# Adding expert results into four sums per token in DRAM, in place of storing eight rows per token

## The chip, the cores and the metric

The kernel runs on one core of one Trainium2 chip. The metric is the device time of one execution in microseconds (us). PE is TensorE (the matrix engine; PEld is its weight load), DVE is VectorE, ACT is ScalarE, POOL is GpSimd and SP is SyncE, which in this kernel only issues DMAs. The core has 16 DMA engines, which carry all of its transfers, whichever engine issued them.

## The reference, cut to what matters

One encoder layer over 512 tokens of width 1024. The first half (input projection, a recurrent branch, differential attention, output projection, layer norm) is untouched by the change. The second half is a mixture of 64 experts, of which each token takes 8:

```python
    _, eidx = lax.top_k(sel, TOP_K)                 # 8 of 64 experts for each token
    w = jnp.take_along_axis(s, eidx, axis=-1)
    w = w / jnp.sum(w, axis=-1, keepdims=True) * ROUTED_SCALE
    ...
        hg = jnp.einsum('nd,edf->nef', tk, we_gate).astype(jnp.float32)
        hu = jnp.einsum('nd,edf->nef', tk, we_up).astype(jnp.float32)
        act = (jax.nn.silu(hg) * hu * gk[..., None]).astype(tk.dtype)
        return jnp.einsum('nef,efd->nd', act, we_down).astype(jnp.float32)
    ...
        ffn = _moe(u, ...)                          # routed + shared expert
        x = _layer_norm(ALPHA * x.astype(jnp.float32) + g2[:, None, :] * ffn, ln2_g[l], ln2_b[l]).astype(dtype)
```

So the output row of a token needs the sum of its eight expert results, plus the shared expert, plus the residual, and then a layer norm.

## The kernel before

The program is written by hand for each engine: every engine runs its own list in order, and semaphores tie the lists together. There is no scheduler; the order on each queue is the order of the code.

**Expert stage.** After routing, the tokens are sorted into *items*. An item has two halves (`h` = 0, 1) of 64 slots each; a half belongs to one expert. An expert with more than 64 tokens takes several halves, and one with few leaves slots empty. There are 52 items (26 pairs, `par` = 0, 1 alternating); the 64 experts' weights are loaded once each, 1 MB each for gate, up and down, into rings of four slots (`gu`, in which gate and up are halves, and `down`). SP issues these loads in `load_gu` and `load_down` (lines 605 to 628). Each load first waits until its ring slot has been read by the copies into `gu_use` and `down_use` (`gu_first`, `gu_second`, `down_taken`), and until the load before it of the same kind has landed. The next expert's gate and up are issued before the present one's down.

For each item the engines do this. POOL gathers the token rows from DRAM (`gather`, L772, an indirect DMA from `u_rows` into `x_rows`). DVE copies gate weights into `gu_use` (L2174), and ACT copies up weights (L1516) and down weights (L1509). PE multiplies (`gate_up`, L1181; `project_down`, L1206). DVE then scales the result into `y_item` and works out the row numbers `y_index` (`result_out`, L2202 and L2206), and POOL scatters the 128 rows into DRAM (`scatter`, L781, an indirect DMA into `y_rows`). Rows of empty slots get a number out of bounds and are not written. `y_rows` has eight rows per token (`T * TOPK` rows of 4 KB); a result of a token goes to the row whose rank among the token's experts it has. That rank comes from a table (`table`, `COLUMNS` = 7 numbers for each token and expert: two that give the token's row, two that give the result's row, of which one is filled by a running count over the experts, L2070, and three for the weight in bf16 parts). `pick_slots` (L1159) brings the columns to the item's slots with a small matmul, and `token_index` and `token_weight` read them from PSUM. A scatter is waited for where its `y_item` buffer is written again, two items later (`y_scattered` in `result_out`). The results of the last two items are not scattered: PE adds them straight from `y_item` at the end (`sum_last`, L1266).

Earlier in the program, during the branch projections, SP fills all of `y_rows` with zeros in eight stores of 2 MB (L553).

**End of the program.** For each of four tiles of 128 tokens, the eight rows of a token must be summed. SP loads them back in eight loads of 2 MB (L673), two for each tile, into four buffers `y_all`; the last four loads wait until a buffer has been read (`rest_read`, `rows_summed`). Of a tile's eight rows, PE adds three (`BY_PE`) by multiplying with the identity (`sum_rows`, L1258) into a PSUM bank, together with the last two items (L1266) and, for the last two tiles, the shared expert (`sum_shared`, L1252). DVE adds the other five into `x1` (`add_first`, L2288 and L2290, and `add_rest`, L2300), then adds the PSUM sum (`sum_in`, L2312), and ACT, POOL and DVE do the layer norm. The result is stored by SP (L680, L683).

Of the kernel before, what the change touches and what calls it, by code (L numbers as in the profile page):

```python
# [35 lines left out]
BY_PE = 3  # L36
# [20 lines left out]
COLUMNS = 7  # L57
# [64 lines left out]
def hybrid_block(nc, x, c, w_ada, b_ada, w_in, conv_w, conv_b, lru_w_a, lru_b_a, lru_w_i, lru_b_i, lru_lambda,  # L122
# [3 lines left out]
    with ctx:  # L126
# [13 lines left out]
        y_rows = nc.dram_tensor("y_rows", [T * TOPK, D], F32, kind="Internal").ap()  # L140
# [100 lines left out]
        token_y = at("token_y", 5.78125, [P, NT])  # L241
# [25 lines left out]
        hi_y = at("hi_y", 200.59375, [P, NT])  # L267
# [31 lines left out]
        y_all = [at(f"y_all{s}", 38 + 16 * s, [P, TOPK // 2, D]) for s in range(4)]  # L299
# [66 lines left out]
        rows_summed, rest_read = sem("rows_summed"), sem("rest_read")  # L366
# [142 lines left out]
        def _(sp):  # L509
# [18 lines left out]
            for n, (kind, b) in enumerate(BLOCKS):  # L528
# [134 lines left out]
            for n in range(2 * NT):  # L663
                if n == 3:
# [3 lines left out]
                if n >= 4:  # L668
                    sp.wait_ge(rest_read, n - 3)
                if n in (4, 6):  # L670
                    sp.wait_ge(rows_summed, n // 2 - 1)
                results = y_rows[n // 2 * P * TOPK:(n // 2 + 1) * P * TOPK, :].rearrange("(p k) d -> p k d", k=TOPK)
                sp.dma_start(y_all[n % 4][:, :, :], results[:, n % 2 * TOPK // 2:(n % 2 + 1) * TOPK // 2, :]  # L673
                             ).then_inc(y_in[n % 4], 16)
                if n == 3:
# [12 lines left out]
        def _(pool):  # L688
# [57 lines left out]
            pool.wait_ge(rows_zeroed, 16 * 2 * NT)  # L746
# [5 lines left out]
            nc.gpsimd.tensor_tensor(rest[:, :, :], weight[:, :, :], table[:, :, :, 4], ALU.subtract).then_inc(rest_ready, 1)  # L752
            pool.wait_ge(part_ready, 3)
            pool.wait_ge(rest_ready, 2)
            nc.gpsimd.tensor_tensor(table[:, :, :, 6], rest[:, :, :], table[:, :, :, 5], ALU.subtract).then_inc(rest_ready, 1)
# [8 lines left out]
            pool.reg_mov(last_result, T * TOPK - 1)  # L764
# [11 lines left out]
            def scatter(item):  # L776
# [3 lines left out]
                pool.reg_alu(last_result, last_result, T * TOPK - 1, ALU.min)  # L780
# [45 lines left out]
        def _(pe):  # L826
# [428 lines left out]
            def sum_rows(t, half):  # L1255
                o, cols = sums(t, half)
                for k in range(BY_PE):
                    last = nc.tensor.matmul(o, ident[:, :], y_all[2 * t % 4][:, k, cols], start=(t < EARLY and k == 0),  # L1258
                                            stop=False)
                if half:  # L1260
                    last.then_inc(rows_summed, 1)
# [10 lines left out]
            for t in range(NT):  # L1272
                if t == 3:
                    sum_shared(3)
                pe.wait_ge(y_in[2 * t % 4], 16 * (2 * t // 4 + 1))
# [9 lines left out]
        def _(act):  # L1285
# [210 lines left out]
            nc.scalar.activation(table[:, :, :, 4], weight[:, :, :], ACT.Copy).then_inc(part_ready, 1)  # L1496
            act.wait_ge(rest_ready, 2)
            nc.scalar.activation(table[:, :, :, 5], rest[:, :, :], ACT.Copy).then_inc(part_ready, 1)
# [90 lines left out]
        def _(dve):  # L1589
# [254 lines left out]
            def merge_first(m):  # L1844
# [4 lines left out]
                if m == KD - 2:  # L1849
                    dve.wait_ge(rows_zeroed, 16 * 2 * NT)  # L1850
# [58 lines left out]
            def token_parts():  # L1909
# [8 lines left out]
                V.tensor_scalar(hi_y[:, :], token_hi[:, :], float(PART * TOPK), -float(SKIP), ALU.mult, ALU.add)  # L1918
                link(V.scalar_tensor_tensor(out=token_lo[:, :], in0=token_hi[:, :], scalar=-float(PART), in1=token_f[:, :],
                                            op0=ALU.mult, op1=ALU.add))  # L1920
                V.tensor_scalar(token_y[:, :], token_lo[:, :], float(TOPK), -1.0, ALU.mult, ALU.add)
# [147 lines left out]
            for t in range(NT):  # L2069
                V.tensor_tensor_scan(out=table[:, t, :, 3], data0=ones_e, data1=chosen[:, t, :], initial=token_y[:, t:t + 1],  # L2070
# [322 lines left out]
```

## Time and profile before

| | |
|---|---|
| time, median of 3 runs | 1310.91 us (1310.37 to 1313.33) |
| the profiled execution: time, span | 1311.36 us, 1309.6 us |
| PE busy in the span | 1258.1 us, 96% |
| DVE, ACT, POOL busy | 64%, 56%, 15% |
| expert stage: from the second item on | 646 to 1258 us |
| end: sums, layer norm, store | 1258 to 1309.6 us |
| DMA moved | 353.67 MB, of which HBM written 47.21 MB |

A program run on one core gives one profiled execution; all times inside the program below are from it, counted from the start of its span. The time of an execution is 1.8 us longer than its span. The share of busy time of an engine says little by itself: what counts is which wait ends last in a stage.

### The profile page before, as it was taken

The numbers are of one execution on the slowest core, as the hardware profiler recorded it, in microseconds if no ns is written. First come the engines' busy times: TensorE is split into PE (matmuls) and PEld (weight loads), VectorE is DVE, ScalarE is ACT, GpSimd is POOL, SyncE is SP. The second block draws the span as 40 slices with busy tenths as digits, with TensorE's granted clock in tenths as the row PEclk, the third lists the DMA queues.
The fourth block names the chain that finished last, engine by engine and source line by source line (L and its number), as shares of the span: only waits on it lengthen the run. The fifth ranks groups of instructions, "written<-read, shape, count | busy, mean of one in ns | idle before, by whom it ended". The sixth has DMA issues, their size and how long they took to land.

```text
span 1309.6 us, 22538 instructions
## 1 busy us (share of the span) xinstructions
PE 1258.1 (96%) x6185; PEld 717.5 (55%) x6185; DVE 836.7 (64%) x1769; ACT 730.6 (56%) x956; POOL 191.3 (15%) x373
## 2 busy tenths in 40 slices
PE   2899999999999999999999999999999999999996
PEld 2678788886777788875433333333333333333332
DVE  5746868576878665798555555555565555555578
ACT  3437353334454432212577777777777777777711
POOL 1000000000010100132122122122221221222100
PEclk9899999999999999999999999999999999999998
DMA  8722356649943281545789999999999999998395
GB/s 323 238 70 97 120 170 225 225 135 283 205 162 77 97 292 39 170 170 217 277 310 378 343 394 409 378 396 402 393 367 403 384 404 387 399 406 322 116 378 239
DMA packets 111442, 353.67 MB, mean 270 GB/s; under 512 B 20478, under 2 KB 59511, under 8 KB 85794
## 3 DMA queue, kind: packets, MB, share of 16 engines
q1 hardware_dynamic: 92482, 303.05, 62.7%
q0 software_dynamic: 18912, 50.01, 10.4%
q8 instruction: 27, 0.44, 0.2%
q14 instruction: 21, 0.17, 0.0%
HBM read 326.08 MB, written 47.21 MB: 285 GB/s over the span
## 4 chain that ended last, share of the span: by engine, by line
PE 84%; DVE 9%; DMA 4%; issue 1%; ACT 1%; POOL 0%; SPq 0%; DVEq 0%; ACTq 0%; POOLq 0%
PE bank L1181 27%; PE bank L1206 13%; PE bank L878 10%; PE bank L880 9%; PE bank L879 9%; PE bank L1168 4%; DMA y_all<-y_rows 3%; PE bank L1191 2%; PE bank L944 2%; DVE acc_first L1643 1%; PE bank L968 1%; PE bank L1070 1%; PE bank L955 1%; DVE stats L1988 1%; DVE x L2300 1%
## 5 line engine op out<-in xcount | busy, mean ns | idle before, releaser
L1181 PE MATMUL bank<-gu_use,x_t 128*64 128x512 f32 x1664 | 368.5, 595 | 0.0
L1516 ACT ACTIVATE gu_use<-gu 128x1024 f32 x208 | 209.1, 1058 | 52.7 <-PE bank L1181 33.3
L1181 PEld LDWEIGHTS bank<-gu_use,x_t 128*64 128x64 f32 x1664 | 114.9, 137 | 216.4 <-issue 216.2
L1509 ACT ACTIVATE down_use<-down 128x2048 f32 x103 | 190.9, 1901 | 0.0
L1206 PE MATMUL bank<-down_use,act_t 128*64 128x512 f32 x832 | 187.4, 592 | 0.0
L878 PE MATMUL bank<-h_hi,w_lo 128*128 128x512 f32 x448 | 184.5, 412 | 2.9 <-DVE h_lo L1665 2.2
L880 PE MATMUL bank<-h_hi,w_hi 128*128 128x512 f32 x448 | 176.2, 393 | 0.0
L879 PE MATMUL bank<-h_lo,w_hi 128*128 128x512 f32 x448 | 176.0, 393 | 0.0
L2174 DVE COPY gu_use<-gu 128x1024 f32 x208 | 133.1, 690 | 53.7 <-PE bank L1181 33.4
L1660 DVE TENSOR_TENSOR w_lo<-stream,w_hi 128x1024 fp32r<-128x1024 f32 x72 | 87.9, 1221 | 101.1 <-ACT w_hi L1296 101.0
L2140 DVE TENSOR_TENSOR pick<-slot_id,places 128x512 bf16<-128x512 f32 x53 | 36.7, 692 | 145.4 <-POOL columns L793 145.4
L1206 PEld LDWEIGHTS bank<-down_use,act_t 128*64 128x64 f32 x832 | 59.7, 137 | 119.0 <-issue 119.0
L772 POOL DMA_INDIRECT x_rows<-u_rows,row_index x52 | 53.7, 1032 | 431.0 <-DVE row_index L2152 241.9
L878 PEld LDWEIGHTS bank<-h_hi,w_lo 128*128 128x128 f32 x448 | 84.9, 190 | 28.1 <-issue 7.7
L880 PEld LDWEIGHTS bank<-h_hi,w_hi 128*128 128x128 f32 x448 | 84.9, 190 | 18.7
L879 PEld LDWEIGHTS bank<-h_lo,w_hi 128*128 128x128 f32 x448 | 85.1, 190 | 17.5 <-issue 1.7
L1296 ACT ACTIVATE w_hi<-stream 128x1024 fp32r<-128x1024 f32 x72 | 75.9, 1055 | 30.4 <-PE bank L880 25.8
L2206 DVE TENSOR_TENSOR y_item<-bank,g_row 128x512 f32<-128x512 f32 x104 | 66.9, 685 | 5.3 <-PE bank L1206 4.5
L2152 DVE TENSOR_SCALAR row_index<-bank 64x1 int32<-64x1 f32 x104 | 23.4, 225 | 63.5 <-PE bank L1159 61.1
L1533 ACT ACTIVATE x_t<-bank 128x512 f32<-128x512 f32 x104 | 56.2, 598 | 4.1 <-PE bank L1168 4.1
L781 POOL DMA_INDIRECT y_rows<-y_item,y_index x50 | 50.2, 1005 | 43.3 <-issue 33.2
L1168 PE MATMUL bank<-ident,x_rows 128*128 128x128 f32 x416 | 55.6, 277 | 0.2 <-ACT x_t L1533 0.2
(323 smaller groups left out, 1655.5 us busy)
## 6 DMA issues: line engine op xcount, KB each, us to landing
gu<-in_we_gate SPq DMA_DIRECT2D x64, 1024.0 KB
gu<-in_we_up SPq DMA_DIRECT2D x64, 1024.0 KB
down<-in_we_down SPq DMA_DIRECT2D x64, 1024.0 KB
stream<-in_w_in SPq DMA_DIRECT2D x28, 1024.0 KB, 7.3
ada_w<-in_w_ada POOLq DMA_DIRECT2D x8, 2048.0 KB, 9.5
y_rows<-zeros SPq DMA_DIRECT2D x8, 2048.0 KB, 16.0
y_all<-y_rows SPq DMA_DIRECT2D x8, 2048.0 KB, 15.5
ada_first<-in_w_ada SPq DMA_DIRECT2D x16, 512.0 KB, 10.8
```

Source lines behind the costliest of these rows:

```text
L878: nc.tensor.matmul(o, w_lo[s][:, k, :], hi[:, k, :], start=(k == 0), stop=False)
L879: nc.tensor.matmul(o, w_hi[s][:, k, :], lo[:, k, :], start=False, stop=False)
L880: last = nc.tensor.matmul(o, w_hi[s][:, k, :], hi[:, k, :], start=False, stop=(k == KD - 1))
L1168: last = nc.tensor.transpose(bank[2 + k // 4][:, k % 4 * P:(k % 4 + 1) * P], x_rows[item.par][:, k * P:(k + 1) * P], ident[:, :])
L1181: last = nc.tensor.matmul(bank[item.par][rows, :], x_t[:, k, rows], gu_use[h][:, :, k, :], start=(k == 0), stop=(k == KD - 1))
L1206: last = nc.tensor.matmul(bank[5 + half][rows, :], act_t[:, f, rows], down_use[h][:, f, cols], start=(f == 0), stop=(f == FE - 1))
L1296: nc.scalar.activation(w_hi[n % 2][:, :, :], stream_of(group), ACT.Copy).then_inc(whi_ready, 1)
L1509: nc.scalar.activation(down_use[h][:, :, :], down[:, bass.ds(slot, 1), :, :].rearrange("p o k n -> p (o k) n"), ACT.Copy).then_inc(down_ta ...
L1516: return nc.scalar.activation(gu_use[h][:, 1, ks, :], gu[:, bass.ds(slot, 1), 1, ks, :].rearrange("p o k n -> p (o k) n"), ACT.Copy)
L1660: V.tensor_tensor(w_lo[n % 2][:, :, :], stream_of(group), w_hi[n % 2][:, :, :].bitcast(F32), ALU.subtract).then_inc(wlo_ready, 1)
L2174: return V.tensor_copy(gu_use[h][:, 0, ks, :], gu[:, bass.ds(slot, 1), 0, ks, :].rearrange("p o k n -> p (o k) n"))
L2206: last = V.tensor_tensor(y_item[item.par][:, cols], bank[5 + half][:, :], g2_row[:, cols], ALU.mult)
```

## The change

The scatters add their rows to what is in DRAM (`compute_op=ALU.add`) in place of storing them. `y_rows` has four rows per token (`SUMS`) in place of eight, one for each combination of item parity and half; so two rows added to the same sum come from items of one parity, and the wait on `y_scattered` in `result_out` stands between them. The row number is now worked out from the token number alone, separately for the two halves of an item. With that the table loses two of its seven columns and the running counts that fill one of them. The zero stores are four in place of eight. At the end one load of 2 MB for each tile brings its four rows, each into a buffer of its own; PE adds two of them and DVE two.

```diff
-BY_PE = 3
+BY_PE = 2
+SUMS = 4
-COLUMNS = 7
+COLUMNS = 5
...
-        y_rows = nc.dram_tensor("y_rows", [T * TOPK, D], F32, kind="Internal").ap()
+        y_rows = nc.dram_tensor("y_rows", [T * SUMS, D], F32, kind="Internal").ap()
...
-        y_all = [at(f"y_all{s}", 38 + 16 * s, [P, TOPK // 2, D]) for s in range(4)]
+        y_all = [at(f"y_all{s}", 38 + 16 * s, [P, SUMS, D]) for s in range(NT)]
...
-                if kind in ("gr", "pr"):
+                if kind in ("gr", "pr") and b < SUMS // 2:
                     part = 2 * b + (kind == "pr")
                     sp.wait_ge(zeros_ready, 1)
...
                 pool.indirect_dma_start(out=y_rows, in_=y_item[item.par][:, :], in_offset=None,
                                         out_offset=bass.IndirectOffsetOnAxis(ap=y_index[item.par][:, 0:1], axis=0),
-                                        bounds_check=last_result, oob_is_err=False
+                                        bounds_check=last_result, oob_is_err=False, compute_op=ALU.add
                                         ).then_inc(y_scattered[item.par], 16)
...
                 for k in range(BY_PE):
-                    last = nc.tensor.matmul(o, ident[:, :], y_all[2 * t % 4][:, k, cols], start=(t < EARLY and k == 0),
-                                            stop=False)
+                    nc.tensor.matmul(o, ident[:, :], y_all[t][:, k, cols], start=(t < EARLY and k == 0), stop=False)
...
-                    for n, part in enumerate((token_hi, token_lo, hi_y)):
+                    for n, part in enumerate((token_hi, token_lo)):
                         last = V.tensor_scalar(table[:, t, :, n], ones[:, 0:NE], part[:, t:t + 1], None, ALU.mult)
...
-            for t in range(NT):
-                V.tensor_tensor_scan(out=table[:, t, :, 3], data0=ones_e, data1=chosen[:, t, :], initial=token_y[:, t:t + 1],
-                                     op0=ALU.mult, op1=ALU.add)
...
-                V.tensor_scalar(y_index[item.par][:, :], kept[item.par][:, :], float(SKIP), None, ALU.add)
+                for h in range(2):
+                    rows = slice(h * HP, (h + 1) * HP)
+                    V.tensor_scalar(y_index[item.par][rows, :], kept[item.par][rows, :], float(SUMS),
+                                    float(SKIP * SUMS + 2 * item.par + h), ALU.mult, ALU.add)
...
+            def add_rows(t):
                 rows = x1[:, t, :]
+                dve.wait_ge(y_in[t], 16)
+                for k in range(BY_PE, SUMS):
+                    if t >= EARLY and k == BY_PE:
+                        link(V.scalar_tensor_tensor(out=rows, in0=rows, scalar=ALPHA, in1=y_all[t][:, k, :], op0=ALU.mult,
+                                                    op1=ALU.add))
+                    else:
+                        link(V.tensor_tensor(rows, rows, y_all[t][:, k, :], ALU.add))
...
-            add_first(0)
-            add_rest(0, 0, TOPK // 2)
+            add_rows(0)
             for t in range(NT - 1):
                 sum_in(t)
-                add_first(t + 1)
-                add_rest(t + 1, 0, 2)
+                add_rows(t + 1)
                 variance(t)
-                add_rest(t + 1, 2, TOPK // 2)
```

**SP's queue at the end of the program.** `y_all_…` are the buffers into which a tile's rows are loaded, `ln2g_row` and `ln2b_row` the rows of the last norm. Before:

```order
L673 DMA y_all_218<-y_rows 128x4096 [waits y_scattered1,route_ready,y_scattered0]
L673 DMA y_all_219<-y_rows 128x4096
L673 DMA y_all_220<-y_rows 128x4096
L673 DMA y_all_221<-y_rows 128x4096 [waits route_ready,gu_half]
L676 DMA ln2g_row<-in_ln_g 128x1024
L677 DMA ln2b_row<-in_ln_b 128x1024
L673 DMA y_all_218<-y_rows 128x4096 [waits rows_summed,rest_read]
L673 DMA y_all_219<-y_rows 128x4096 [waits rest_read]
L673 DMA y_all_220<-y_rows 128x4096 [waits rows_summed,rest_read]
L673 DMA y_all_221<-y_rows 128x4096 [waits rest_read]
```

With the change:

```order
L666 DMA y_all_216<-y_rows 128x4096 [waits y_scattered1,route_ready,y_scattered0]
L666 DMA y_all_217<-y_rows 128x4096
L669 DMA ln2g_row<-in_ln_g 128x1024
L670 DMA ln2b_row<-in_ln_b 128x1024
L666 DMA y_all_218<-y_rows 128x4096
L666 DMA y_all_219<-y_rows 128x4096 [waits route_ready,gu_half]
```

Four loads went, with the waits on buffers that had to be read first, and the two rows of the norm moved ahead of the third tile's load.

**PE's list for the last tile of tokens**, after the third tile's sums. Before:

```order
L1252 MATMUL bank<-shared_down,shared_act_t 128x512 [waits sums_read]
L1252 MATMUL bank<-shared_down,shared_act_t 128x512 x3
L1258 MATMUL bank<-y_all_220,ident 128x512 [waits y_in2]
L1258 MATMUL bank<-y_all_220,ident 128x512 x5
L1266 MATMUL bank<-y_item_191,spot_228 128x512
```

With the change:

```order
L1245 MATMUL bank<-shared_down,shared_act_t 128x512 [waits sums_read]
L1245 MATMUL bank<-shared_down,shared_act_t 128x512 x3
L1251 MATMUL bank<-y_all_219,ident 128x512 [waits y_in3]
L1251 MATMUL bank<-y_all_219,ident 128x512 x3
L1256 MATMUL bank<-y_item_189,spot_226 128x512
```

Each tile's sum over the loaded rows is four matmuls in place of six (each is two instructions in the trace), and the tile waits for a load of its own.

**DVE's list for the second tile of tokens** (`x` is `x1`; `tail_sums` holds the norm's sums). Before:

```order
L2288 TENSOR_TENSOR x_68<-x_68,y_all_220 128x1024 [waits y_in2]
L2300 TENSOR_TENSOR x_68<-x_68,y_all_221 128x1024 [waits y_in3,rest_read]
L2300 TENSOR_TENSOR x_68<-x_68,y_all_221 128x1024 [waits dve_step]
L2323 TENSOR_SCALAR rstd<-tail_sums 128x1 [waits squares_out,dve_step]
L2300 TENSOR_TENSOR x_68<-x_68,y_all_221 128x1024 [waits y_in3]
L2300 TENSOR_TENSOR x_68<-x_68,y_all_221 128x1024 [waits dve_step]
L2335 SCALAR_TENSOR_TENSOR x_68<-x_68,tail_sums,ln2g_row 128x512 [waits ln2_in,rest_read]
```

With the change:

```order
L2279 TENSOR_TENSOR x_68<-x_68,y_all_217 128x1024 [waits y_in1]
L2279 TENSOR_TENSOR x_68<-x_68,y_all_217 128x1024 [waits dve_step]
L2297 TENSOR_SCALAR rstd<-tail_sums 128x1 [waits squares_out,dve_step]
L2309 SCALAR_TENSOR_TENSOR x_68<-x_68,tail_sums,ln2g_row 128x512 [waits ln2_in]
L2309 SCALAR_TENSOR_TENSOR x_68<-x_68,tail_sums,ln2g_row 128x512
```

Two additions of 128x1024 are left of five, and none stands between the tile's variance and its norm.

## Rows read from the trace of the kernel before

**Rows 1.** Stretches: length; PE, PEld, DVE, ACT, POOL busy (instructions); clock, DMA share, GB/s.

```profile
646.00:700.00 54.00, 54.00 (x282) 20.74 (x282) 28.99 (x72) 43.80 (x47) 12.24 (x29) 1.00 0.83 314
700.00:1100.00 400.00, 400.00 (x2088) 155.93 (x2086) 225.38 (x575) 310.42 (x338) 88.06 (x199) 1.00 0.99 391
1100.00:1210.00 110.00, 110.00 (x574) 42.66 (x572) 60.22 (x153) 85.23 (x93) 25.03 (x56) 1.00 0.93 374
760.00:950.00 190.00, 190.00 (x992) 73.99 (x990) 106.66 (x272) 147.83 (x160) 42.30 (x96) 1.00 1.00 398
```

**Rows 2.** What SP's queue waited for, 760 to 950 us (total, times, longest).

```profile
SPq L464 <- DMA gu<-in_we_up: 42.8, 19, 3.3
...
SPq L617 <- DVE gu_use L2174: 1.7, 1, 1.7
```

**Rows 3.** Timeline around the last expert's load: start, duration, idle before and its releaser.

```profile
1203.63 0.34 SPq L619 DMA_DIRECT2D gu<-in_we_up  x1
...
1209.84 2.00 ACT L1516 ACTIVATE gu_use<-gu 128x1024 f32 x2 [0.78 <-DMA gu<-in_we_up]
```

**Rows 4.** Timeline of the end: SP, PE and DVE.

```profile
1246.63 1.85 SPq L673 DMA_DIRECT2D y_all<-y_rows  x4
...
1258.33 5.42 PE L1258 MATMUL bank<-y_all,ident 128*128 128x512 f32 x12
...
1263.59 3.60 PE L1266 MATMUL bank<-y_item,spot 128*128 128x512 f32 x8
...
1267.02 5.31 PE L1258 MATMUL bank<-y_all,ident 128*128 128x512 f32 x12
...
1269.26 2.48 DVE L2300 TENSOR_TENSOR x<-x,y_all 128x1024 f32<-128x1024 f32 x2 [0.21 <-DMA y_all<-y_rows]
...
1277.02 5.42 PE L1258 MATMUL bank<-y_all,ident 128*128 128x512 f32 x12 [1.25 <-DMA y_all<-y_rows]
...
1285.70 3.60 PE L1252 MATMUL bank<-shared_down,shared_act_t 128*128 128x512 f32 x8
...
1294.29 3.60 PE L1266 MATMUL bank<-y_item,spot 128*128 128x512 f32 x8
...
1297.64 0.69 DVE L2312 TENSOR_TENSOR x<-x,bank 128x512 f32<-128x512 f32 x1
...
1300.41 0.21 DVE L1601 BATCH_NORM_AGGREGATE moments<-stats 128x2 f32<-128x12 f32 x1
```

**Rows 5.** The stretch in which the rows of `y_all` come in, as in rows 1.

```profile
1250.00:1290.00 40.00, 38.75 (x103) 16.13 (x100) 32.93 (x48) 6.96 (x10) 2.94 (x2) 1.00 1.00 424
```

**Rows 6.** The DMA queue that POOL issues to: packets, MB, share of 16 engines.

```profile
q0 software_dynamic: 18912, 50.01, 10.4%
```

**Rows 7.** DMA issues: count, KB of each, median us from issue to landing.

```profile
ada_w<-in_w_ada POOLq DMA_DIRECT2D x8, 2048.0 KB, 9.5
...
x_rows<-u_rows,row_index POOLq DMA_INDIRECT x52, 8.4
y_rows<-y_item,y_index POOLq DMA_INDIRECT x50, 10.0
```

**Rows 8.** Timeline of two items in the middle of the expert stage.

```profile
908.05 0.15 DVE L2202 TENSOR_SCALAR y_index<-kept 128x1 int32<-128x1 f32 x1
...
908.38 7.09 PE L1181 MATMUL bank<-gu_use,x_t 128*64 128x512 f32 x32
...
910.37 1.00 POOL L781 DMA_INDIRECT y_rows<-y_item,y_index  x1 [0.54 <-issue]
...
920.28 7.09 PE L1181 MATMUL bank<-gu_use,x_t 128*64 128x512 f32 x32
```

**Rows 9.** DVE in the routing stage, around the running counts.

```profile
603.59 1.22 DVE L2070 TENSOR_TENSOR_SCAN table<-ones,token_y,chosen 128x64 bf16<-128x64 f32 x4
605.52 0.23 DVE L2076 TENSOR_SCALAR one_int<-bank 128x64 int32<-128x64 f32 x1 [0.71 <-PE bank L1093]
```

**Rows 10.** PE's largest wait from 280 to 470 us (total, times, longest).

```profile
PE bank L878 <- issue: 1.8, 1, 1.8
```

More of the change, by code:

```diff
@@ L662, in _ @@
             sp.wait_ge(route_ready, 1)
-            for n in range(2 * NT):
-                if n == 3:
+            for t in range(NT):
+                if t == 3:
                     sp.wait_ge(gu_half, pairs * 4)
                     sp.wait_ge(route_ready, 1)
[L668 to L675, printed above, removed]
+                sp.dma_start(y_all[t][:, :, :], y_rows[t * P * SUMS:(t + 1) * P * SUMS, :].rearrange("(p k) d -> p k d", k=SUMS)
+                             ).then_inc(y_in[t], 16)
+                if t == 1:
                     sp.dma_start(ln2g_row[:, :], ln2_g.partition_broadcast(P)).then_inc(ln2_in, 16)
@@ L763, in _ @@
             pool.reg_mov(last_row, T - 1)
-            pool.reg_mov(last_result, T * TOPK - 1)
+            pool.reg_mov(last_result, T * SUMS - 1)
             def gather(item):
@@ L1495, in _ @@
             act.wait_ge(weight_ready, 2)
-            nc.scalar.activation(table[:, :, :, 4], weight[:, :, :], ACT.Copy).then_inc(part_ready, 1)
+            nc.scalar.activation(table[:, :, :, 2], weight[:, :, :], ACT.Copy).then_inc(part_ready, 1)
             act.wait_ge(rest_ready, 2)
-            nc.scalar.activation(table[:, :, :, 5], rest[:, :, :], ACT.Copy).then_inc(part_ready, 1)
+            nc.scalar.activation(table[:, :, :, 3], rest[:, :, :], ACT.Copy).then_inc(part_ready, 1)
             slot_reg = act.alloc_register("slot")
@@ L2161, in token_weight @@
                     rows, col = slice(h * HP, (h + 1) * HP), COLUMNS * h
[L2162 to L2165 removed]
+                    V.tensor_scalar(picked[item.par][rows, 0:1], bank[7][rows, col:col + 1],
+                                    bank[7][rows, col + 1:col + 2], None, ALU.add)
+                    last = V.tensor_scalar(picked[item.par][rows, 1:2], bank[7][rows, col + 2:col + 3],
+                                           bank[7][rows, col + 3:col + 4], bank[7][rows, col + 4:col + 5], ALU.add, ALU.add)
                 last.then_inc(slots_read, 1)
@@ L2281, in _ @@
             result_out(last_item)
-            def add_first(t):
+            def add_rows(t):
                 rows = x1[:, t, :]
-                dve.wait_ge(y_in[2 * t % 4], 16 * (2 * t // 4 + 1))
-                if t < EARLY:
-                    last = V.tensor_tensor(rows, rows, y_all[2 * t % 4][:, BY_PE, :], ALU.add)
-                else:
-                    last = V.scalar_tensor_tensor(out=rows, in0=rows, scalar=ALPHA, in1=y_all[2 * t % 4][:, BY_PE, :],
-                                                  op0=ALU.mult, op1=ALU.add)
-                last.then_inc(rest_read, 1)
-                dve.wait_ge(rest_read, 2 * t + 1)
-            def add_rest(t, first, last_k):
-                rows = x1[:, t, :]
-                dve.wait_ge(y_in[2 * t % 4 + 1], 16 * (2 * t // 4 + 1))
-                for k in range(first, last_k):
-                    last = V.tensor_tensor(rows, rows, y_all[2 * t % 4 + 1][:, k, :], ALU.add)
-                    if k < TOPK // 2 - 1:
-                        link(last)
-                if last_k == TOPK // 2:
-                    last.then_inc(rest_read, 1)
-                    dve.wait_ge(rest_read, 2 * t + 2)
+                dve.wait_ge(y_in[t], 16)
[5 more added lines that the diff above has]
+                        link(V.tensor_tensor(rows, rows, y_all[t][:, k, :], ALU.add))
             def sum_in(t):
```

23 lines of the change are left out of this document (6 added, 17 removed).

## The prediction

> **What bounds the kernel now.** I read the stretches first [rows 1]. In the expert stage PE is busy in all of every stretch, 400.00 of 400.00 us in the longest. One item takes 11.9 us, the distance between the two starts of L1181 [rows 8], and 52 items make the stage. So PE sets the end, but the same rows show a second resource at its limit: the DMA share is 0.99 over 700 to 1100 us, and 1.00 at 398 GB/s over 760 to 950 us. Next I read what SP's queue waited for in those 190 us [rows 2]: 42.8 us for an earlier load of up weights to land, and only 1.7 us for DVE to free a ring slot. So there the weight stream runs as fast as the DMA engines let it, not as fast as the ring allows. The third view is the end of that stream [rows 3]: the last expert's up weights, issued at 1203.63, are what ACT's copy at 1209.84 had waited for, by 0.78 us. The stream arrives with no lead left even at its end. PE and the DMA engines are both nearly full, and anything that lengthens the stream reaches PE.
>
> The end of the program [rows 4, 5] is another stage: between 1250 and 1290 us the eight loads of `y_all` keep the engines at 1.00 and 424 GB/s, PE waits for them once (1.25 us at 1277.02) and DVE's additions finish just as PE does.
>
> **The change, the end of the program.** After it PE has, from 1258.33 on, four tiles of 8 instructions over loaded rows (two rows, two halves, each in two passes) and 8 over the last items, and 8 for the shared expert in tile 4: nine groups of 8. Groups of 8 that follow each other start 3.43 us apart (1263.59 to 1267.02), and the last one drains in 3.60 [rows 4]. 9 × 3.43 = 30.9 and 0.2 of drain, so PE ends near 1289.4 where it ended at 1294.29 + 3.60 = 1297.9. What feeds it: 8.4 MB of rows and 1 MB for the norm at 424 GB/s are 22 us; issued from 1246.63 they are in by about 1271, and tile 4's rows are needed at about 1282. In the kernel before, four loads issued at the same time were in at 1269.26, where DVE's wait for one ends [rows 4]. DVE has two additions of 1.24 us per tile in place of five (2.48 for two), so it is idle when PE delivers; before, it took the first half of the last sum only at 1297.64, though PE had it ready over a microsecond earlier. After PE's end two halves' work remain for it as one: 0.69 for the sum and 0.69 for the statistics, so the aggregate that started at 1300.41 starts near 1290.9. From there everything is as it was. **Gain 9.5 us.** If the last adding scatters land later than the stores did, the first loads start later; the first 2 MB need 5 us of transfer and PE wants them 11.7 us after the issue, which covers some 5 us of that.
>
> **The change, the scatters.** The price of an added row is nowhere in this trace. Sizes first: the software queue moved 50.01 MB [rows 6]; 8 × 2.10 MB were `ada_w` [rows 7], and the other 33.2 MB are 52 gathers and 50 scatters of the same kind of rows, so the scatters moved about 16.3 MB. An add must get the old row from DRAM before it can write the new one. From below the price is nothing (the old row comes beside the new one, at no cost to the engine); I exclude a gain, since no byte is saved. The nearest row for a read of scattered 4 KB rows is the gather, which lands in 8.4 us where the scatter takes 10.0 [rows 7]; an add priced as a scatter and a gather together moves 16.3 MB more. From above I take two more transfers per row, 32.6 MB, for an engine that also waits between read and write. I choose one more transfer, since reading the old row is the one thing that must be done. At the stage's own 398 GB/s that is 16.3 / 0.398 = 41 us of all 16 engines.
>
> Of these 41 us part falls into DMA time that was idle: 17% of 54 us, 1% of 400 and 7% of 110 [rows 1], that is 9.2 + 4.0 + 7.7 = 20.9 us up to 1210, where the last load is wanted. A late stream finds its ring slots free, so I let it use all of that; the rest, 41 − 21 = **20 us, is time by which the last loads come late, and PE waits for it.** If bunching keeps the stream from using the early idle time it is 29; with the slack that a copy has before PE (one item ahead, some 2 us) it is 18.
>
> The Trainium skill has a rule against the change here (Collectives: The Full Stack, The bandwidth ceiling): a reducing transfer runs at about half the rate of a copying one, 32.35 against 62.28 GB/s, not because the add costs cycles but because it reads two sources through the same read ring. By that the price would be 0.93 of a further copy, 38 us of engine time, and the sum would be 3 us lower; no run here shows an add yet.
>
> **Edits with no price.** The running counts (1.22 us, L2070) lie before a wait of 0.71 us for PE's ranks [rows 9]; without them DVE waits 1.9 us and nothing moves. Four zero stores less, 8.4 MB: PE's largest wait in that part of the program is 1.8 us and not for a load [rows 10], so nobody waits for what they shared the engines with; if somebody did, it would be a gain of those 1.8 us at most. The narrower table takes 4 of 14 columns from four small matmuls per item; at 7.09 / 32 us for 512 columns [rows 8] that is some 7 ns an item, 0.4 us in all, left out. The row number takes a second DVE instruction of 0.15 us [rows 8] in an engine busy 225 of 400 us [rows 1]; what queues behind it is the scaling into `y_item`, for which PE's `project_down` waits only after the 7.09 us of the next `gate_up`. All together: nothing. `result_out` also waits on `y_scattered`: a scatter issued at 910.37 must have landed at 908.05 + 2 × 11.9 = 931.9, 21.5 us later [rows 8], and it lands in 10.0, so an add may take twice as long before DVE stops there.
>
> **The sum.** The profiled execution took 1311.36 us, 0.45 above the median. 1311.4 − 9.5 + 20 = 1321.9, or 1321.5 against the median.
>
> **Rivals.**
> *The engines have room (faster).* At the end of this same trace they move 424 GB/s [rows 5], so the 398 at share 1.00 may not be a ceiling: the share counts a packet as busy while it waits. From 646 to 1210 us they moved 54 × 0.314 + 400 × 0.391 + 110 × 0.374 = 214.5 MB [rows 1]; with 16.3 more, 230.8 MB at 424 GB/s take 544 of these 564 us. Then PE never waits and the time is 1311.4 − 9.5 = 1301.9. Its place is SP's waits for landings, and it decides where the added engine time stays under 21 + 9.5 = 30 us, three quarters of a second transfer per row. The same holds if the add is cheap. For it: the gap between 398 and 424. Against it: 190 us in a row at 398 with SP always waiting for a landing, and indirect rows mixed in there and not at the end. The Trainium skill gives a copy of 16 MB at 425 GB/s and a ceiling of 435 (DMA: Bandwidth & Descriptors, Where 436 GB/s comes from); rows 5 agree, rows 1 do not reach it.
> *The add costs two transfers or more (much slower).* 82 us of engine time leave 61 that PE waits: 1363; halfway, 41 and 1342. Against it: nothing but that the rows give no sign of it. Past 21.5 us of landing the wait in `result_out` would come on top.
> *The change doesn't shorten the end.* If late adds hold the first loads back by 8 us, PE starts about 3 us later: the gain is 6.5, the forecast 1325. I count it into the forecast's own range.
>
> **How the numbers follow.** The forecast (PE waits 10 to 31 us, 1312 to 1333): 0.42. Room in the engines, 1300 to 1308: 0.33. Between the two, 1308 to 1313: 0.08. Dearer adds, above 1333: 0.17. About 0.2% (2.6 us) is what a measurement of this kernel can tell from no change. Faster 0.33, within 0.2% 0.09, slower 0.58. The range reaches from the first rival's end to half of the dear case, 1300 to 1340, and leaves out some 0.14; the forecast's own is 1312 to 1333.
>
> **What will show it.** Right: PE idle of 10 to 31 us between 646 and 1260, ended by `gu_use` or `down_use` copies that wait for loads; DMA share 1.00 to the last load, issued 15 to 30 us later than 1203; scatters' landing a few us over 10.0; PE's last tile 9.5 us nearer to its first. Wrong: items still 11.9 us apart to the end (the engines had room), or SP waiting for ring slots as before; or DVE stopping in `result_out`, which would mean that landing, not bandwidth, is the price.

## The result, and the profile after

The changed kernel takes **1336.67 us** (median of 4 runs, 1334.52 to 1340.57), the kernel before, in runs beside it, 1311.68. The ratio is 1.0183, with a 95% interval of 1.0161 to 1.0205: 25 us slower, where 10.6 were forecast. The profiled execution has a span of 1332.8 us, 23.2 more than before. Three stretches make these 23.2. The expert stage, from the first `gate_up` to the first matmul of the end, took 1258.33 − 632.46 = 625.9 us and now takes 1290.29 − 631.46 = 658.8: **+33.0**. The end took 1309.6 − 1258.33 = 51.3 and takes 1332.8 − 1290.29 = 42.5: **−8.8**. And the stage starts 1.0 us earlier.

The lines of the change have moved: `gate_up` is L1174, `project_down` L1199, `scatter` L774, the copies into `gu_use` L1506 (ACT, up) and L2158 (DVE, gate). The stretches of the kernel after (length; PE, PEld, DVE, ACT, POOL busy; clock, DMA share, GB/s), against [rows 1]:

```profile
646.00:700.00 54.00, 54.00 (x280) 20.67 (x278) 29.60 (x76) 42.82 (x46) 14.05 (x29) 1.00 0.88 319
700.00:1100.00 400.00, 384.81 (x1971) 149.98 (x1968) 216.61 (x572) 293.53 (x318) 103.68 (x192) 0.98 1.00 363
1100.00:1210.00 110.00, 103.54 (x518) 39.83 (x516) 57.48 (x149) 75.64 (x83) 26.44 (x52) 0.97 1.00 361
760.00:950.00 190.00, 175.89 (x896) 69.24 (x892) 100.18 (x267) 132.88 (x146) 46.03 (x85) 0.96 0.99 359
1210.00:1236.00 26.00, 26.00 (x138) 9.89 (x134) 15.80 (x44) 21.29 (x25) 6.50 (x12) 1.00 1.01 372
```

PE is no longer busy throughout: 15.2 us are missing in the longest stretch and 6.5 in the one after it. The DMA share is 1.00 in both, so 1100 to 1210 us, which had idle DMA time before (0.93), has none now. Yet in the first stretch it only rose from 0.83 to 0.88. And at share 1.00 the engines are counted at 363 GB/s where they had 391 at 0.99.

What kept PE waiting is one step away from it, at the copies. What ACT and DVE waited for from 640 to 1290 us of the kernel after (total, times, longest):

```profile
ACT gu_use L1506 <- DMA gu<-in_we_up: 55.9, 20, 9.2
...
DVE gu_use L2158 <- DMA gu<-in_we_gate: 20.3, 19, 7.7
```

The same two in the kernel before, 640 to 1240 us:

```profile
ACT gu_use L1516 <- DMA gu<-in_we_up: 14.8, 16, 2.9
...
DVE gu_use L2174 <- DMA gu<-in_we_gate: 9.0, 14, 1.3
```

Not one of the largest waits in the stage is DVE's for a scatter that had not landed. The queue that POOL issues to moved the same bytes in the same packets as in [rows 6], with more of the engines' time, and the scatters landed 1.4 us later than in [rows 7] (DMA queues and issues of the kernel after):

```profile
q0 software_dynamic: 18912, 50.02, 13.6%
...
x_rows<-u_rows,row_index POOLq DMA_INDIRECT x52, 8.4
y_rows<-y_item,y_index POOLq DMA_INDIRECT x50, 11.4
```

13.6% of 1332.8 us are 181.3 us of all 16 engines, against 10.4% of 1309.6, 136.2: **45.1 us more**. (The shares are given to 0.1%, so such a time is good to some 0.7 us and a difference of two to 1.3.) The other large queue did not pay: with 16.8 MB less to move, it fell from 62.7% (821.1 us) to 57.8% (770.4), and it has 771.2 in the first experiment below, which moves the same bytes without adds.

One stall, in order of time (start, duration, idle before and its releaser), shows the whole mechanism:

```profile
788.12 7.09 PE L1174 MATMUL bank<-gu_use,x_t 128*64 128x512 f32 x32
...
802.03 1.90 DVE L2158 COPY gu_use<-gu 128x1024 f32 x3 [7.69 <-DMA gu<-in_we_gate]
...
804.76 1.06 ACT L1506 ACTIVATE gu_use<-gu 128x1024 f32 x1 [9.20 <-DMA gu<-in_we_up]
...
806.74 0.70 PE L1184 MATMUL bank<-ident,acted 128*128 128x128 f32 x2 [8.10 <-DVE acted L2175]
...
809.73 7.35 PE L1174 MATMUL bank<-gu_use,x_t 128*64 128x512 f32 x32
```

Items start 11.9 us apart; these two are 21.6 apart, 9.7 lost at once, because a gate load and an up load had not landed. (PE's wait is put down to DVE's `acted`. That waited for ACT's `silu`, which stood behind the late up copy in ACT's list and started at 805.72.) Adding up what the starts of L1174 lie apart beyond 11.9 us, ten places of 0.9 to 9.7 us make 32.5 of the 33.0. Around such a place the clock falls as well:

```profile
798.00:810.00 12.00, 3.69 (x20) 2.34 (x18) 4.06 (x13) 5.24 (x8) 0.00 (x0) 0.73 0.87 322
```

PE had nothing to do from 798.6 to 806.7 us; from 804 to 810 us its granted clock is 0.50, the lower of its two levels, 1.2 GHz (0.73 is the mean of the 12 us). So not all of the 33.0 us is idle time. The whole stage, before and after:

```profile
632.46:1258.33 625.87, 625.08 (x3223) 242.49 (x3220) 346.68 (x878) 473.88 (x513) 132.18 (x300) 1.00 0.92 363
...
631.46:1290.29 658.83, 636.39 (x3223) 246.79 (x3221) 354.36 (x930) 473.21 (x513) 162.52 (x300) 0.98 0.95 344
```

PE was idle for 22.4 us (658.83 − 636.39) against 0.8, which is 21.6 of the 33.0. The other 11.3 us are the same 3223 matmuls, busy longer: at three of the ten places (0.9, 1.7 and 1.9 us) PE does not stop at all and is only slower, at mean clocks of 0.93, 0.87 and 0.86, right behind a stall. How much of the 11.3 us PE would otherwise have waited for the late stream, no run separates.

The end of the program, against [rows 3, 4]:

```profile
1238.11 0.34 SPq L617 DMA_DIRECT2D gu<-in_we_up  x1
...
1279.76 0.81 SPq L666 DMA_DIRECT2D y_all<-y_rows  x2
...
1281.86 0.98 SPq L666 DMA_DIRECT2D y_all<-y_rows  x2
...
1290.29 3.70 PE L1251 MATMUL bank<-y_all,ident 128*128 128x512 f32 x8
...
1293.83 3.60 PE L1256 MATMUL bank<-y_item,spot 128*128 128x512 f32 x8
...
1297.26 3.60 PE L1251 MATMUL bank<-y_all,ident 128*128 128x512 f32 x8
...
1317.86 3.60 PE L1256 MATMUL bank<-y_item,spot 128*128 128x512 f32 x8
...
1322.94 0.21 DVE L1591 BATCH_NORM_AGGREGATE moments<-stats 128x2 f32<-128x12 f32 x1
```

The last up load is issued 34.5 us later than before. The nine groups of PE start 3.45 us apart on average ((1317.86 − 1290.29) / 8), none waits for a load, and the aggregate of the last tile starts 32.65 us after the first group.

### The profile page after: what moved, and what is told of

Its sections match the earlier page's. It is cut to its first block, busy times and chain, and to the rows that moved or that the text cites. A ratio compares the mean times of both kernels' runs of the same rounds, so it can differ in the third digit from the quotient of the medians.

```text
span 1332.8 us, 22519 instructions
## 1 busy us (share of the span) xinstructions
PE 1262.8 (95%) x6169; PEld 719.1 (54%) x6169; DVE 829.0 (62%) x1799; ACT 729.7 (55%) x956; POOL 219.8 (16%) x373
## 3 DMA queue, kind: packets, MB, share of 16 engines
q1 hardware_dynamic: 89794, 286.27, 57.8%
q0 software_dynamic: 18912, 50.02, 13.6%
## 4 chain that ended last, share of the span: by engine, by line
PE 55%; DMA 33%; DVE 8%; issue 2%; ACT 1%; SPq 1%; POOL 0%; ACTq 0%; DVEq 0%
DMA gu<-in_we_up 33%; PE bank L871 10%; PE bank L873 9%; PE bank L872 9%; PE bank L1174 9%; PE bank L1199 4%; PE bank L937 2%; PE bank L1063 1%; DVE acc_first L1633 1%; PE bank L961 1%; PE bank L1161 1%; PE bank L1251 1%; PE bank L1256 1%; PE bank L948 1%; DVE stats L1976 1%
## 5 line engine op out<-in xcount | busy, mean ns | idle before, releaser
L1174 PE MATMUL bank<-gu_use,x_t 128*64 128x512 f32 x1664 | 373.3, 602 | 0.0
L1506 ACT ACTIVATE gu_use<-gu 128x1024 f32 x208 | 209.7, 1059 | 100.5 <-DMA gu<-in_we_up 55.9
L1174 PEld LDWEIGHTS bank<-gu_use,x_t 128*64 128x64 f32 x1664 | 115.9, 138 | 220.7 <-issue 220.5
L1199 PE MATMUL bank<-down_use,act_t 128*64 128x512 f32 x832 | 187.4, 592 | 0.0
L2158 DVE COPY gu_use<-gu 128x1024 f32 x208 | 132.7, 689 | 51.6 <-PE bank L1174 22.8
L1199 PEld LDWEIGHTS bank<-down_use,act_t 128*64 128x64 f32 x832 | 59.6, 137 | 119.0 <-issue 119.0
L774 POOL DMA_INDIRECT y_rows<-y_item,y_index x50 | 79.8, 1597 | 49.2 <-issue 39.7
L1161 PE MATMUL bank<-ident,x_rows 128*128 128x128 f32 x416 | 59.0, 288 | 0.3 <-ACT x_t L1523 0.2
```

Of the source, the lines that this page charges most:

```text
L1161: last = nc.tensor.transpose(bank[2 + k // 4][:, k % 4 * P:(k % 4 + 1) * P], x_rows[item.par][:, k * P:(k + 1) * P], ident[:, :])
L1174: last = nc.tensor.matmul(bank[item.par][rows, :], x_t[:, k, rows], gu_use[h][:, :, k, :], start=(k == 0), stop=(k == KD - 1))
L1199: last = nc.tensor.matmul(bank[5 + half][rows, :], act_t[:, f, rows], down_use[h][:, f, cols], start=(f == 0), stop=(f == FE - 1))
L1506: return nc.scalar.activation(gu_use[h][:, 1, ks, :], gu[:, bass.ds(slot, 1), 1, ks, :].rearrange("p o k n -> p (o k) n"), ACT.Copy)
L2158: return V.tensor_copy(gu_use[h][:, 0, ks, :], gu[:, bass.ds(slot, 1), 0, ks, :].rearrange("p o k n -> p (o k) n"))
```

## The experiments

The theory after the result, **engine time**: an added row costs the DMA engines what one more stored row would; the weight stream is late by what idle DMA time does not take in. Rivals: the **add's own wait** (an add holds something up, whatever the load of the engines), a **fixed price** for each add that has nothing to do with the load, and the **new layout** (ring, loads or order of the changed kernel, not the add). "Engine time" below is the share of the queue q0 times the span.

**The change without the add.** Rows that share a sum now overwrite each other.

```diff
-                                        bounds_check=last_result, oob_is_err=False, compute_op=ALU.add
+                                        bounds_check=last_result, oob_is_err=False
```

> The changed kernel whole, but its scatters store rows in place of adding them; so each of a token's four rows holds one result only, not a sum. Everything else stays: four rows, four loads at the end, the two instructions for the row number. Engine time (the read of the old row keeps the DMA engines busy, and PE waits for weights): the items are 11.9 us apart again, and only the shorter end is left, 1303 us (1311.7 less 8.8). Waits of the add itself (its landing, its longer issue on POOL): 1303 too. Layout (four rows per token, rows of one token nearer to each other, are slower to write): the time stays near 1335.

Measured: 1303.54 us (1301.15 to 1306.68), ratio 0.9936 (0.9913 to 0.9958). Its stretches:

```profile
700.00:1100.00 400.00, 399.03 (x2082) 155.52 (x2080) 229.53 (x608) 310.14 (x337) 87.86 (x199) 1.00 0.99 390
1100.00:1210.00 110.00, 110.00 (x574) 42.60 (x572) 61.47 (x162) 85.27 (x92) 24.70 (x56) 1.00 0.94 372
```

They are nearly those of the kernel before. With everything else of the change in place the stage takes 627.3 us (630.71 to 1258.03, where PE's first group of the end starts) against 625.9, and the engine time is 10.6% of 1300.5, 137.9 us. The new layout is out as the cause: 31.5 of the 33.0 us come with the adds. Against this run the adds of the changed kernel cost 181.3 − 137.9 = 43.4 us of engine time. What is left is the gain of the end.

**The add alone**, in the kernel before.

```diff
-                                        bounds_check=last_result, oob_is_err=False
+                                        bounds_check=last_result, oob_is_err=False, compute_op=ALU.add
```

> The kernel before with one thing changed: its scatters add to the eight rows per token, which hold zeros, in place of storing. The end of the program is the old one. Engine time: the expert stage grows as in the changed kernel, by 32 to 33 us: 1344. Waits of the add itself: 1344 too. Layout: no change, 1312.

Measured: 1347.74 us (1343.95 to 1354.3), ratio 1.0286 (1.0246 to 1.0326), 35.4 us over the kernel before in the same set of runs (1312.29). Its stretch and its queue:

```profile
700.00:1100.00 400.00, 385.71 (x1974) 149.88 (x1972) 212.70 (x542) 294.01 (x319) 104.33 (x192) 0.98 1.00 363
```

```profile
q0 software_dynamic: 18912, 50.02, 13.7%
```

13.7% of 1342.2 are 183.9 us, 47.7 more than before: 0.95 us of all engines for each of 50 scatters. So the adds alone do what the changed kernel does, and pay nothing back at the end.

**A second plain store in place of the add**, in the kernel before; the waits on `y_scattered` count both.

```diff
...
+                pool.indirect_dma_start(out=y_again, in_=y_item[item.par][:, :], in_offset=None,
+                                        out_offset=bass.IndirectOffsetOnAxis(ap=y_index[item.par][:, 0:1], axis=0),
+                                        bounds_check=last_result, oob_is_err=False
+                                        ).then_inc(y_scattered[item.par], 16)
...
-                wait(dve, y_scattered[item.par], item.pair * 16)
+                wait(dve, y_scattered[item.par], item.pair * 32)
```

> The kernel before, with each item's rows stored twice, the second time into another tensor of the same size; no adds. That moves as many more bytes as the adds read. Engine time: a further 4 KB row takes nearly the time on an engine that the add adds to one, so the stage grows by 25 to 35 us: 1337 to 1347. Waits of the add itself: there is none, and the stores land as before: within 3 us of 1312.

Measured: 1348.63 us (1344.21 to 1351.0), ratio 1.0282 (1.0249 to 1.0315), +36.3: the same as the adds, and 1.6 us past what engine time gave (1337 to 1347).

```profile
700.00:1100.00 400.00, 383.95 (x1960) 149.38 (x1958) 211.26 (x539) 292.12 (x316) 114.39 (x219) 0.98 1.00 390
```

```profile
q0 software_dynamic: 26112, 66.45, 13.5%
```

16.4 MB of plain rows more are 13.5% of 1342.5, 181.2 us, 45.0 more than before. No add is in this kernel, so a loss of this size needs no wait of the add's own; whether there is one all the same is for the runs with shorter loads and with both loads below. The counters tell the two apart where the time doesn't: here 390 GB/s, with adds 363. The difference over 400 us, 10.8 MB, fits the old rows of the 32 adds issued in that stretch (10.5 MB, at 16.4 MB for 50); that it is these rows is inferred from the size, since no counter shows them.

**Adds in every second item only**, in the kernel before.

```diff
-                                        bounds_check=last_result, oob_is_err=False
+                                        bounds_check=last_result, oob_is_err=False,
+                                        **({"compute_op": ALU.add} if item.par else {})
```

> The kernel before with adds for the items of one parity only; the other items store. Engine time with idle time that takes up the first part: the adds cost 45 us of engine time in all, of which some 13 were taken up; half of them cost 22, of which 9 to 13 are taken up, so the stage grows by 9 to 13 us: 1321 to 1325. A fixed price for each add that PE sees whole (landing, issue): half of 32, 1328.

Measured: 1327.41 us (1322.77 to 1331.21), ratio 1.0112 (1.0072 to 1.0151), +15.1. This is above what engine time expected and near the fixed price, and the interval covers both: inconclusive between the two. Its queue, 12.3% of 1325.9, is 163.1 us, 26.9 more than before and more than half of 47.7; less the 15.1, idle time took in 11.8, about what it took in under all adds (47.7 − 35.4 = 12.3).

**Room made for the adds**: the changed kernel with shorter loads of the down weights. (The 26 MB in the expectation are 50 times 128 whole rows; of these the rows of filled slots move, 16.3 MB.)

```diff
-                sp.dma_start(down[:, bass.ds(slot, 1), :, :].rearrange("p o k n -> p (o k n)"),
-                             we_down[0][bass.ds(e, 1)].rearrange("o (p k) n -> p (o k n)", k=FE)).then_inc(down_in, 16)
+                part = FE * D if end is None else FE * D * 3 // 4
+                sp.dma_start(down[:, bass.ds(slot, 1), :, :].rearrange("p o k n -> p (o k n)")[:, 0:part],
+                             we_down[0][bass.ds(e, 1)].rearrange("o (p k) n -> p (o k n)", k=FE)[:, 0:part]).then_inc(down_in, 16)
```

> The changed kernel with all its adds, but from the fifth expert on each load of the down weights brings only three quarters of each partition's row: 60 loads lose about 0.26 MB each, about 16 MB in all, which is what the reads of the adds come to (50 transfers of 128 rows of 4 KB are 26 MB written and as much read, of which 16.3 MB counts as the extra data in the prediction). It leaves out a quarter of the down weights of those experts, and the matmuls run over what stood in the ring. Engine time theory (an add costs the DMA engines one more transfer, and nothing else): with about 41 us of other transfers gone the stage loses its stalls, and the time is that of the same kernel with plain stores, about 1303 us (1302 to 1308). Theory that an add holds up the queues behind it or its own chain, whatever the load of the engines: it stays near the changed kernel, 1330 to 1340 us.

Measured: 1309.62 us (1302.7 to 1318.15), beside 1314.36 of the kernel before in these runs; ratio 0.9972 (0.9947 to 0.9998). That is 1.6 us over the range of engine time and far from the other theory: with all its adds the kernel lost the greater part of its loss (1.0183 to 0.9972, where no add at all gives 0.9936). The rest is nearly all one place. PE's starts of `gate_up`:

```profile
775.26 7.09 PE L1175 MATMUL bank<-gu_use,x_t 128*64 128x512 f32 x32
787.32 7.09 PE L1175 MATMUL bank<-gu_use,x_t 128*64 128x512 f32 x32
804.69 8.89 PE L1175 MATMUL bank<-gu_use,x_t 128*64 128x512 f32 x32
818.39 7.09 PE L1175 MATMUL bank<-gu_use,x_t 128*64 128x512 f32 x32
830.28 7.09 PE L1175 MATMUL bank<-gu_use,x_t 128*64 128x512 f32 x32
```

Two intervals are 5.5 and 1.8 us too long, with slower matmuls in the second; those around them are 11.9. The span is 6.3 us over that of the kernel without adds (1306.8 against 1300.5). The loads gave back less than I had reckoned: the queue that carries them took 56.5% of 1306.8, 738.3 us, 32.9 less than without adds (771.2), while q0 took 49.0 more (186.9 against 137.9). 16 us more than without adds were left, and idle time took in 10 of them.

**Both loads at once**: the add and the second store, in the kernel before.

```diff
-                                        bounds_check=last_result, oob_is_err=False
+                                        bounds_check=last_result, oob_is_err=False, compute_op=ALU.add
...
+                pool.indirect_dma_start(out=y_again, in_=y_item[item.par][:, :], in_offset=None,
...
```

> The kernel before, with the add into its row buffer and a second plain scatter of the same rows into a second buffer: both of the earlier edits at once. Engine time theory: about 48 + 45 = 93 us more of the 16 engines' time, of which the idle time takes in the 9 to 13 us that the runs have shown: 80 to 84 us, about 1392 us (1385 to 1402). With the 21 us of idle time that the prediction assumed it is about 1384 us. If adds and stores shared a cost (one wait for the landing of both, say) it would be well below, 1350 to 1375 us.

Measured: 1395.42 us (1391.13 to 1396.23), ratio 1.0614 (1.0583 to 1.0644), +81.1, within the range of engine time. Its queue, and its first stretch:

```profile
q0 software_dynamic: 26112, 66.46, 16.4%
...
646.00:700.00 54.00, 52.48 (x268) 20.12 (x268) 26.73 (x68) 41.61 (x45) 17.54 (x29) 1.00 0.88 319
```

The engine time is 16.4% of 1394.5, 228.7 us, 92.5 more; idle time took in 11.4. The two prices add up, as they must if both are time of the same engines, and the loss takes the whole second price, since the idle time was used up by the first. Were the add's price a wait of its own, the idle time would have served the store here as it did alone, and the sum would be 35.4 + 36.3 = 71.7; the 81.1 lie just beyond what the intervals of the three runs leave of that. By the times alone, without any counter, an add on top of the store costs 81.1 − 36.3 = 44.8 us and a store on top of the add 81.1 − 35.4 = 45.7, the same within some 6 us.

**Adds in the first or in the last half of the stage.** These separate two readings of the step that I had by then in doubt: how much idle DMA time a late stream can use. POOL's loop over the items is cut in two (pairs 0 to 11 are scattered in the first part), with the add in one part only:

```diff
-            over_items(pool, step, None)
...
+            with pool.Fori(1, 13) as pair:
+                for par in range(2):
+                    step(Item(pair, par, None), False, False, False)
+            how[0] = STORE
+            with pool.Fori(13, pairs - 1) as pair:
+                for par in range(2):
+                    step(Item(pair, par, None), False, False, False)
...
```

> The kernel before, with adds in the first 24 of its 50 scatters (to about 943 us) and plain stores in the rest. At 0.95 us of 16 engines' time for each add (47.7 us for 50 in the run with all of them) this is 22.9 us. The prediction's step, by which a late stream uses all of the idle 20.9 us up to the last load, those after 943 us too: PE waits 2 us, about 1313 us (1311 to 1317). Rival step, by which a stall of PE is lost at once and the idle time counts only where the adds are, and is only used once the stream has fallen behind the ring: of the idle 12 us ahead of 943 some 3 of the first 54 us and some 3 to 4 after them, so PE waits 16 to 17 us, about 1328 us (1323 to 1332).

> The kernel before, with adds in the last 26 of its 50 scatters (from about 943 us) and plain stores in the first 24. 26 x 0.95 = 24.8 us of engine time, with about 9 us of idle time between 943 and 1210 us, nearly all of it after 1100. By the prediction's step and by its rival alike PE waits 15 to 16 us, about 1327 us (1322 to 1331); under the prediction's step it is the dearer half by 13 us, under the rival the two halves cost about the same. Were the adds dear only where the stream has no lead yet, early in the stage, this run would be near 1312.

Measured: early 1332.48 us (1329.3 to 1338.81), ratio 1.0138 (1.0107 to 1.017); late 1325.89 (1324.74 to 1338.31), ratio 1.0111 (1.007 to 1.0152); the kernel before 1314.61 in these runs, so +17.9 and +11.3. The prediction's step wanted 1311 to 1317 for the early half. It falls; the early half costs no less than the late one. The rival step had 1323 to 1332 for the early half and 1322 to 1331 for the late one; the early one came 0.5 us above its range. The stretches of the early one (its profiled execution is a long one, 1337.69 us):

```profile
646.00:700.00 54.00, 54.00 (x280) 20.73 (x280) 28.62 (x72) 43.50 (x46) 14.66 (x29) 1.00 0.87 313
700.00:943.00 243.00, 231.52 (x1180) 89.55 (x1178) 127.09 (x323) 174.65 (x190) 61.91 (x114) 0.98 1.00 356
943.00:1100.00 157.00, 150.88 (x773) 58.68 (x770) 84.53 (x216) 115.61 (x128) 32.36 (x72) 0.97 0.98 371
1100.00:1210.00 110.00, 110.00 (x576) 42.98 (x576) 61.68 (x157) 85.69 (x92) 23.76 (x54) 1.00 1.01 407
```

Of 24.1 us more engine time (12.0% of 1336.0), only some 6 were taken in by the medians, and none in this execution, whose span is 26.4 us over that of the kernel before. PE loses 11.5 us while the adds run and 6.1 soon after. From 1100 us on the engines are full at 407 GB/s with no add among them, but PE's lost time does not come back: all that the later idle time could do is to let the stream, not PE, catch up. In the late one PE is undisturbed up to 943 us and loses 8.0 of 110 us at the end (102.05):

```profile
700.00:943.00 243.00, 241.89 (x1266) 94.46 (x1264) 135.66 (x350) 187.61 (x204) 52.88 (x120) 1.00 0.99 387
943.00:1100.00 157.00, 155.65 (x812) 60.49 (x810) 88.19 (x223) 120.75 (x131) 43.02 (x79) 1.00 1.01 370
1100.00:1210.00 110.00, 102.05 (x504) 39.46 (x502) 53.94 (x136) 74.83 (x82) 26.37 (x49) 0.95 1.00 369
```

The cut of the loop by itself shows no cost: in the parts without adds PE is busy 110.00 of 110 us in the early run and 241.89 of 243 in the late one.

No run pointed to a kernel that computes the sums and is faster than both: without adds the end cannot load four rows for eight, and with them the stage pays more than the end gives.

## Why the prediction was wrong in its size

**The step that failed** is the idle time. The prediction held that a late stream finds its ring slots free, and let it use all of 20.9 us. Of the three parts, 4.0 and 7.7 were used in full (shares 1.00 and 1.00), but of the 9.2 us from 646 to 700 us only 2.7 (0.83 to 0.88). The reason stands in SP's own waits in these 54 us, in the kernel after:

```profile
SPq L624 <- ACT down_use L1499: 13.5, 3, 7.2
SPq L615 <- DVE gu_use L2158: 10.1, 1, 10.1
```

At this point the stream was not late: SP waited for ring slots, as it did before the change (13.5 and 8.8 us in the same stretch of that trace). The engines fell idle just where these waits are, ahead of the loads that SP issued at 658.93 and 677.60:

```profile
658.00:660.00 2.00, 2.00 (x12) 0.72 (x10) 1.01 (x2) 2.00 (x2) 1.17 (x2) 1.00 0.17 62
...
676.00:678.00 2.00, 2.00 (x12) 0.72 (x10) 1.43 (x3) 1.75 (x4) 0.00 (x0) 1.00 0.19 39
```

With the add and the second store together the share of these 54 us is 0.88 again. [rows 2], from which the prediction read that the ring does not hold the stream up, cover only 760 to 950 us; from 646 to 700 us the trace of the kernel before had these waits for slots already. Idle time ahead of the lateness could not be used, and idle time behind a stall came too late for PE, as the run with early adds shows. So 4.0 + 7.7 + 2.7 = 14.4 is what the stage had, good to a few us, since 0.01 of share over 400 us is 4.0 us. The other runs say 6 to 14 us (engine time less the growth of the median: 12.3 with all adds, 8.7 with the second store, 11.8 with half the adds, 11.4 with both loads, 6.2 early, 14.0 late); the intervals of their ratios are 4 to 5 us to either side, and none of them reaches 20.9. The prediction had this case as a bound only ("if bunching keeps the stream from using the early idle time it is 29").

**The price of an add** was a smaller miss: 41 us were forecast and 43.4 to 47.7 came (43.4 against the same kernel without adds, 45.1 against the kernel before, 47.7 with the adds alone). The choice between the bounds, one more transfer, was right: a plain second store of the same rows costs 45.0. What was mis-sized is the rate. The prediction took the stage's mean of 398 GB/s, but 16.4 MB of these rows in 45.0 us are 365 GB/s. The two misses together: 45.1 − 14.4 = 30.7 of the 33.0 measured, where 41 − 21 gave 20. The rest of 2.3 is within the rounding of the shares. The prediction had no term for slower matmuls. They do not explain the late stream, since the engines were full (1.00, 1.00 and 1.01) from 700 us to the last load. That PE's idle time alone, 21.6 us, comes so near the 20 forecast is chance: the last up load came 34.5 us late. The Trainium skill's rule (Collectives: The Full Stack, The bandwidth ceiling) made a reducing transfer 1.93 copies. Here an added row took 1 + 43.4 / 45.0 = 1.96 to 1 + 47.7 / 45.0 = 2.06 stored ones: about two, and the rounding does not tell it from 1.93. The page speaks of collectives; these runs show the ratio for scattered rows, not the reason that the page gives for it.

**The end** was right: 9.5 forecast, 8.8 measured. From the first group to the aggregate the sum gave 32.6 us and the trace has 32.65; the 0.7 lies behind the aggregate, where the span took 1309.6 − 1300.41 = 9.2 before and 1332.8 − 1322.94 = 9.9 after.

**Edits with no price**: right as far as the runs can tell. The stage starts 1.0 us earlier than before, and 1.75 in the run without adds (630.71); but with the old layout it starts anywhere from 629.61 (adds late) to 632.46, so neither can be put down to these edits. In `result_out` nothing waited for `y_scattered`; landing at 11.4 us is far inside the 21.5 that the code leaves.

**The rivals.** That the engines have room falls: over 700 to 1100 us the stage carried 390 GB/s with the second store where it carried 391 before, and the items do not stay 11.9 us apart. Dearer adds fall as well, 45 is far from 82. That the change does not shorten the end falls. **The signs** named ahead came as written: copies into `gu_use` waiting for loads, share 1.00 to the last load, landing a little over 10.0. The last up load came 34.5 us late where 15 to 30 were given, and PE's loss of 33 us, 21.6 of it idle, lies just past the forecast's own 10 to 31. One sign of being wrong came too, from 646 to 700 us only: SP waiting for ring slots as before.

## What to carry to other kernels

An accumulating DMA of these 4 KB rows was worth about two storing ones in time of the DMA engines; before moving sums into it, look for the share of these engines in the stage where it will run, not where it saves something. In this stage, bound by compute with a full weight stream beside it, an added transfer cost its whole engine time, less the idle time that lies between the moment the stream has lost its lead and the moment its load is wanted. Do not pool the idle time of a stage: here what lay ahead of the lateness was shut off by the full ring, and what lay behind a stall gave PE nothing back.

## What the runs showed of the hardware that I had not expected

The counters do not show what an add moves besides its own row: the queue's bytes and packets are those of a plain store (18912 and 50.02 MB), and the counted rate over 700 to 1100 us fell from 391 to 363 GB/s. The time that packets took shows it. HBM's totals are the same with and without adds too, but they go by whole issues: the second store raised what was written by 26.2 MB (47.21 to 73.42), 50 times 128 rows, where the queue moved 16.4 MB more. The issue on POOL is dearer: 1.60 us for each adding scatter (the groups of costliest instructions of the kernel after) against 1.00 in [rows 8] and for the plain ones beside the second store, under the same load. The run with shorter loads has the same 1.60 and little of the loss, so nobody waited for it here.

```profile
L774 POOL DMA_INDIRECT y_rows<-y_item,y_index x50 | 79.8, 1597 | 49.2 <-issue 39.7
```

And a stall can cost more than its own length. In the run with shorter loads PE was idle for 3.9 us up to 801.7; its granted clock was 0.50 (1.2 GHz) from 802 to 808 us, and the `gate_up` behind the stall took 8.89 us instead of 7.09.
